# The front stage's output matrices on GpSimd, table pieces between evictions, states and rows earlier, and up-projection weights in pairs of chunks

## The chip, the cores and the metric

The kernel runs one decoder layer on the 8 cores of one Trainium2 chip. Every core runs the same program on its own data: one prompt of 2,048 tokens and 16 short sequences of 8 tokens (128 sample rows), so 2,176 rows of 1,024 channels in 17 tiles of 128 rows. The weights are the same on all cores. The metric is the time of the slowest core in microseconds (us). A core has five instruction queues that work in order and wait for each other through semaphores: TensorE (PE) for matrix products, VectorE (DVE), ScalarE (ACT), GpSimd (POOL) and SyncE (SP). SP only starts transfers (DMA); GpSimd starts transfers and computes.

## The reference

Only the parts that the change touches are written out; the rest of the layer is named in a line.

```
mod = silu(c) @ w_ada + b_ada          # six rows of 1024: shift, scale, gate, twice
h   = rms_norm(x, g1) * (1 + scale_m) + shift_m
z   = h @ w_in                         # columns: S5 input | u | v | gate_a | gate_b
# S5 branch: 32 groups, 64 complex states each
a_bar = exp(lam * dt);  b_bar = (a_bar - 1) / lam * B
h_t   = a_bar * h_(t-1) + b_bar * u_t  # sample rows start at the given state
y     = real(C h) + D * u
# then: GLU of gelu(y); chunked gMLP branch; gated merge
x1  = x + gate_m * (merged @ w_out)
h2  = rms_norm(x1, g2) * (1 + scale_f) + shift_f
f   = (gelu(conv(h2 @ w_up)[gate half]) * conv(...)[value half]) @ w_down
out = rms_norm(x1 + gate_f * f, final_g)
```

## The kernel before, in words

The program is a chain of five stages. Between the first and the second, and where SBUF is given to other tiles, all engines meet at a barrier, so the next stage starts when the slowest engine of the one before is done.

**Front stage** (`stage_front`, 0 to 195.7 us). The recurrence is worked out in chunks of 8 tokens, and this stage builds its matrices. `APr` and `APi` hold powers 0 to 8 of the state factor. VectorE forms `WP` from powers and input weights (`wp_group`, four groups of two powers each: 4 products of 128x512 into `wvt` and 4 sums of 64x512). TensorE turns each power (`la_kc`: 8 transposes into a PSUM region that ScalarE copies to `LA`, then 16 small products into one bank that VectorE masks into `KC`, function `kc`). `LC`, from powers and output weights, is four groups of the same form as `WP` (`lc_group`, lines 558 and 564). `table_angle` and `table` make tables of sine and cosine, 1 MB per group of four: an add and a compare-and-subtract of 128x1024 on VectorE (lines 457 and 577), a sine on ScalarE (line 387), and a store by SP (line 172) to `scr_tab` in device memory, which the next stage reads back. Two tiles `E` hold them, so a new table waits until the store of the one before has landed. `factors` makes the small factor array `F` from which all tables come.

In the same stage each x tile is scaled and turned. ScalarE finds the root mean square (`stats`), VectorE makes a diagonal matrix `dg` of the reciprocals (`diag`), TensorE multiplies x by it (`turn`, eight steps of 512 columns per block of 4 tiles, three PSUM banks in turn), and ScalarE and VectorE take turns to write `hT` with the modulation (`evict`, lines 394 and 591). `modulation` needs the first four pieces of `w_ada` (`mod` on TensorE). `proj` multiplies `hT` by the first 512 columns of `w_in`, and ScalarE copies to `uT` (`u_evict`). `row(j)` computes four further pieces of the modulation rows; GpSimd loads their weights, adds the bias and stores the row. The order on each engine is written out by hand in the lists of calls at the end of each engine's block.

**S5 stage** (`stage_s5`, 195.7 to 313.8 us). VectorE runs eight steps of the scan (lines 1060 to 1093). Each step n needs its table from `scr_tab`, and the sums `la(n)` of TensorE (line 861), which may begin when step n-1 has read its PSUM region (the add on line 1069). Before, SP loads the sample rows' states here, TensorE turns them (line 929), ScalarE copies them to `sT`, and VectorE multiplies them by the eighth power (`states`, lines 1035 to 1042) inside step 0. `past(b)` turns one of four blocks of earlier convolution rows, which all arrive in one tile (`past_gy`). `mod(j)` makes the last modulation rows.

**Mix stage** (to 606.9 us): gMLP branch, GLU and merge. GpSimd and SP load its weights.

**Out stage** (`stage_out`, to 691.8 us): product with `w_out`, residual, second norm. SP loads x again (`xtB`, 7 slots) and two modulation rows spread over 128 partitions (`gs`, `sh`).

**FFN stage** (`stage_ffn`, to the end). The 22 pairs of 128 columns of `w_up` (chunks) are run over tokens 0 to 1023 (part 0), and then over the rest (part 1) with the first half of `w_down`'s products between. GpSimd loads `w_up` in chunks of 128 columns and two transfers each into 4 slots (lines 1158 and 1159), `w_down` in 8 pieces (line 1752) between chunks 2 to 9, and multiplies gate by value (line 1762).

The functions that the change touches, with the line numbers of the profile:

## Time and profile before

| what | value |
|---|---|
| median of 3 runs | 1216.62 us (1213.63 to 1255.02) |
| profiled execution, its own time | 1216.94 us |
| span of its slowest core (core 2) | 1215.4 us |
| spans of the 8 cores | 1188.6 to 1215.4 us |
| busy on core 2 | PE 86%, DVE 63%, ACT 41%, POOL 28% |
| mean granted TensorE clock | 0.928 to 0.938 of full speed |

All rows below are of core 2. A row of the timeline gives start, busy time, engine and line, operation, tiles, and in brackets how long the engine was idle before and for whom it waited. A row ending in x4 merges four instructions. The span leaves out 1.5 us at the ends of the execution.

### The profile page before, as it was taken

How to read it: one execution, taken by the hardware profiler on the slowest of the kernel's cores; microseconds unless marked ns; L12 is line 12 of the kernel's file. 1: busy time of each engine (PE TensorE's matmuls, PEld its weight loads, DVE VectorE, ACT ScalarE, POOL GpSimd, SP SyncE). 2: the span in 40 equal slices, each digit the busy share in tenths (PEclk: the TensorE clock that was granted, in tenths of full speed). 3: DMA queues.
4: the chain of work that ended last, by engine and by line, in shares of the span. 5: the costliest groups of instructions: out<-in, count | busy, mean ns of one | idle time of the engine just before them, and what ended most of it. 6: DMA issues, size and time to landing. Idle time of an engine off the chain costs nothing. (4 is left out here: it accounts for less than half of the span.)

```text
span 1215.4 us, 18949 instructions; the slowest of 8 cores (1188.6 to 1215.4 us)
## 1 busy us (share of the span) xinstructions
PE 1043.8 (86%) x6448; PEld 559.1 (46%) x6544; DVE 765.1 (63%) x1228; ACT 495.6 (41%) x729; POOL 342.0 (28%) x315
## 2 busy tenths in 40 slices
PE   2698743399799989999989699889999999997997
PEld 2576522144556544444444344334444455554443
DVE  5644576879466545555569577557532899997332
ACT  2643431055444434454445354334411555553111
POOL 3000010221410021111002267546322655642222
PEclk9898885578899989999999899999999999999999
DMA  9953256745730073544089999998333866640222
GB/s 156 209 155 54 38 142 139 158 73 104 80 59 1 2 70 40 74 66 48 1 288 251 221 136 132 136 106 82 36 113 112 122 69 64 65 49 17 79 110 98
DMA packets 179499, 120.23 MB, mean 99 GB/s; under 512 B 126404, under 2 KB 163044, under 8 KB 179340
## 3 DMA queue, kind: packets, MB, share of 16 engines
q0 software_dynamic: 148336, 52.47, 40.6%
q1 hardware_dynamic: 31068, 66.53, 17.6%
q8 instruction: 54, 0.88, 0.3%
q14 instruction: 41, 0.34, 0.1%
HBM read 147.28 MB, written 23.61 MB: 141 GB/s over the span
## 5 line engine op out<-in xcount | busy, mean ns | idle before, releaser
L1858 PE MATMUL pp<-hT,gy_region 128*128 128x512 bf16 (+1 forms) x1374 | 309.8, 381 | 13.6 <-DMA gy_region<-w_up 10.0
L1858 PEld LDWEIGHTS pp<-hT,gy_region 128*128 128x128 bf16 x1408 | 136.3, 98 | 178.3 <-issue 19.2
L1870 PE MATMUL pp<-wdn,aT 128*128 128x512 bf16 x733 | 160.8, 379 | 3.2 <-DVEq L2044 2.4
L1762 POOL TENSOR_TENSOR aT<-Cg,Cv 128x1024 bf16<-128x1024 f32 (+1 forms) x44 | 103.3, 2347 | 72.4 <-DVE Cv L1974 40.1
L1870 PEld LDWEIGHTS pp<-wdn,aT 128*128 128x128 bf16 x748 | 73.1, 98 | 90.3 <-issue 2.5
L1158 POOL DMA_DIRECT2D gy_region<-w_up x44 | 41.1, 934 | 166.7 <-DVE xtB L1657 101.3
L1774 POOL TENSOR_TENSOR x1t<-x1t,yt 128x512 f32<-128x512 f32 x34 | 43.0, 1266 | 131.2 <-DVE yt L2011 131.2
L1922 ACT ACTIVATE junk<-x1t 128x1024 bf16<-128x1024 f32 x17 | 18.0, 1056 | 146.2 <-POOL x1t L1774 146.2
L1511 DVE SCALAR_TENSOR_TENSOR tB<-tB,tZ 128x512 f32<-128x512 f32 (+1 forms) x40 | 24.4, 611 | 79.1 <-ACT tZ L1397 79.1
L1895 ACT ACTIVATE Cv<-pp,bcv,wc 128x1024 f32<-128x1024 f32 (+1 forms) x44 | 52.7, 1198 | 52.6 <-PE pp L1858 52.4
L1895 ACT ACTIVATE Cg<-pp,bcv,wc 128x1024 f32<-128x1024 f32 (+1 forms) x44 | 52.8, 1201 | 49.5 <-PE pp L1858 49.4
L1329 PE MATMUL pp<-hT,wga 128*128 128x512 bf16 (+1 forms) x315 | 66.3, 352 | 4.8 <-DMA wyb<-w_gm_out 4.4
L1344 PE MATMUL pp<-hT,wgb 128*128 128x512 bf16 (+1 forms) x313 | 64.5, 346 | 0.4
L1615 PE MATMUL pp<-wo_gated,mergedT 128*128 128x512 bf16 x249 | 58.2, 384 | 2.1 <-PEq L1222 1.6
L2011 DVE TENSOR_TENSOR yt<-pp,gf_bc 128x512 f32<-128x512 f32 x34 | 23.4, 688 | 55.1 <-PE pp L1870 52.7
L1911 ACT ACTIVATE Cg<-Cg 128x1024 f32<-128x1024 f32 (+1 forms) x44 | 46.2, 1049 | 21.7 <-DVE Cg L1974 20.4
L861 PE MATMUL pp<-uT,LA 32*128 32x272 bf16 x256 | 26.9, 389 | 29.9 <-PEq L46 25.1
L1965 DVE SCALAR_TENSOR_TENSOR Cg<-pp,wc,Cg 128x1023 f32<-128x1023 f32 x22 | 28.2, 1282 | 38.6 <-ACT Cg L1895 38.6
L1329 PEld LDWEIGHTS pp<-hT,wga 128*128 128x128 bf16 x320 | 29.1, 99 | 35.6 <-issue 6.2
L1393 ACT ACTIVATE tA<-pp 128x512 f32<-128x512 f32 (+1 forms) x40 | 21.3, 532 | 56.2 <-PE pp L1329 56.2
L1344 PEld LDWEIGHTS pp<-hT,wgb 128*128 128x128 bf16 x320 | 29.0, 98 | 30.2
L284 PE MATMUL pp<-dg,xt 128*128 128x128 f32 x256 | 34.9, 296 | 5.9 <-DVE dg L585 5.9
(326 smaller groups left out, 1884.7 us busy)
## 6 DMA issues: line engine op xcount, KB each, us to landing
gy_region<-w_up POOLq DMA_DIRECT2D x88, 256.0 KB, 5.8
xt<-x SPq DMA_DIRECT2D x17, 512.0 KB, 8.5
xtB<-x SPq DMA_DIRECT2D x17, 512.0 KB, 8.0
x_scratch<-xtB SPq DMA_DIRECT2D x17, 512.0 KB, 9.7
x1t<-x_scratch SPq DMA_DIRECT2D x17, 512.0 KB, 3.2
y<-x1t SPq DMA_DIRECT2D x17, 512.0 KB, 2.6
wad<-w_ada POOLq DMA_DIRECT2D x8, 1024.0 KB, 12.7
wdn<-w_down POOLq DMA_DIRECT2D x8, 704.0 KB, 23.7
```

The lines of the kernel that those rows point to most:

```text
L284: ins = e.matmul(pb[g % 3][:, tt * 128:(tt + 1) * 128], xt[t % NX][:, k * 128:(k + 1) * 128], dg[t % NX][:], start=True, stop=True)
L1158: e.dma_start(out=K.wu[n % K.NW][:, :, 0, :], in_=cw(K.wup[:, i * 128:(i + 1) * 128])).then_inc(K.s_wu[n % K.NW], 16)
L1329: ins = e.matmul(pb[0][:, 0:tn], wga[r][:, k, :], hT[:, k, t0:t0 + tn], start=(k == 0), stop=(k == 7))
L1344: ins = e.matmul(pb[1][:, 0:tn], wgb[r][:, k, :], hT[:, k, t0:t0 + tn], start=(k == 0), stop=(k == 7))
L1615: ins = e.matmul(pb[2 * (t % 2) + h], mergedT[:, k, t * 128:(t + 1) * 128], w[:, k, h * 512:(h + 1) * 512], start=(k == 0), stop=(k == 7))
L1762: e.tensor_tensor(aT[:, i, 0:m], Cg[n % 2][:, 0:m], Cv[n % 2][:, 0:m], ALU.mult).then_inc(s_at, 1)
L1774: e.tensor_tensor(x1t[m % 2][:, sl], x1t[m % 2][:, sl], yt[:, sl], ALU.add).then_inc(s_yr, 1)
L1858: ins = e.matmul(ps[:, c0:c0 + n_], W[:, k, half, :], h2T[:, k, t0 + c0:t0 + c0 + n_], start=(k == 0), stop=(k == 7))
L1870: ins = e.matmul(ps[:, h * 512:(h + 1) * 512], aT[:, kc, loc:loc + 128], wdn[:, kc, h * 512:(h + 1) * 512], start=(kc == 0), stop=(kc == 21))
L1895: e.activation(C[:, 0:m], pp[at[un] % 4][:, halo:halo + m], AF.Identity, bias=bcv[:, c:c + 1], scale=wc[:, c, 2:3]).then_inc(s_tap, 1)
L1911: e.activation(Cg[n % 2][:, 0:m], Cg[n % 2][:, 0:m], AF.Gelu_apprx_tanh).then_inc(s_ge, 1)
L1965: e.scalar_tensor_tensor(C[:, 1:NA], ps[:, 0:NA - 1], wc[:, c, 1:2], C[:, 1:NA], ALU.mult, ALU.add).then_inc(s_t1, 1)
```

## The change

1. GpSimd computes the four `LC` groups, in the unused last quarter of `hT`: one before it asks for `wU`, the others inside the first three rounds of its row loop. VectorE's `lc_group` is gone. Both engines' `evict(3)` wait for all four.
2. VectorE's third `WP` group stands ahead of `modulation`. The table factors are cut into four pieces between and after the evictions of block 2, and the first table into four in block 3. Later tables use x slots in place of `E`, so none waits for a store.
3. ScalarE's `stats` stand between the copies of `u_evict`. Diagonals have 4 buffers instead of 8 and are made ahead of `kc(4)` and `kc(6)`.
4. The states are loaded, turned and multiplied in the front stage. `row(j)` stands one block earlier on TensorE and ScalarE.
5. In the S5 stage `past(b)` stands later, and `la(2)` ahead of `mod(4)`.
6. The first four x tiles and one pair of modulation rows of the out stage are loaded during the mix stage, and x has 11 slots.
7. `w_up` is loaded in 11 pairs of chunks (256 columns) into 2 slots of twice the size, and `w_down`'s pieces follow every second chunk.

```diff
-        dg = [mk("dg%d" % i, [128, 128]) for i in range(NX)]
+        dg = [mk("dg%d" % i, [128, 128]) for i in range(4)]
...
+        ktmp = E[1][:, 0:512].rearrange("p (q c) -> p q c", q=4)
+        EB = [E] + [[xt[2 * i + 1], xt[2 * i + 2]] for i in range(3)]
+        stn = [E[i][0:32, :] for i in range(2)]
...
+                for h in range(2):
+                    e.dma_start(out=stn[h][0:16, :], in_=K.sre[:, h * 1024:(h + 1) * 1024]).then_inc(s_st, 16)
+                    e.dma_start(out=stn[h][16:32, :], in_=K.sim[:, h * 1024:(h + 1) * 1024]).then_inc(s_st, 16)
...
+                steps = 0
+
+                def lc_group(jg):
+                    nonlocal steps
+                    if jg:
+                        e.wait_ge(s_lcd, 4 * jg)
+                    lv = [hT[:, 2 * i:2 * i + 2, 1536:2048].bitcast(F32).rearrange("p s (a b) -> p s a b", a=16) for i in range(4)]
+                    for i, (A_, C_) in enumerate(((APr, CTr), (APi, CTi), (APr, nCTi), (APi, CTr))):
+                        e.tensor_tensor(lv[i], p2(A_, 2 * jg + 1), w2(C_[:]), ALU.mult).then_inc(s_lc, 1)
+                    steps += 4
+                    for ri in range(2):
+                        for gi in range(2):
+                            sl = slice(gi * 64, (gi + 1) * 64)
+                            e.wait_ge(s_lc, steps)
+                            if ri or gi:
+                                e.wait_ge(s_lcd, 4 * jg + 2 * ri + gi)
+                            e.tensor_tensor(K.LC[sl, 2 * jg:2 * jg + 2, ri, :, gi * 16:(gi + 1) * 16], lv[2 * ri][sl], lv[2 * ri + 1][sl], ALU.subtract).then_inc(s_lcd, 1)
+                e.wait_ge(s_lcz, 1)
+                e.wait_ge(s_CT, 10)
+                e.wait_ge(s_wc, 4)
+                e.wait_ge(s_ap, 1)
+                lc_group(0)
                 e.wait_ge(s_mps, 3)
...
                         e.wait_ge(s_rrow, j)
+                    if j < 3:
+                        lc_group(j + 1)
                     e.dma_start(out=rbad[:], in_=K.bada.rearrange("(o n) -> o n", o=1)[:, cs].to_broadcast([17, 512])).then_inc(s_rb, 16)
+                    e.wait_ge(s_lcd, 4 * min(j + 2, 4))
...
+                        if q == 0 and b < 4:
+                            e.wait_ge(s_rev, b + 1)
+                        if b == 0 and q == 1:
+                            e.wait_ge(s_sT, 1)
...
                 turn(0)
+                states_turn()
                 la_kc(2)
                 la_kc(3)
+                row(0)
                 turn(1)
                 proj(0)
-                row(0, 0)
+                row(1)
                 la_kc(4)
                 la_kc(5)
                 turn(2)
                 proj(1)
-                row(1, 1)
+                row(2)
                 la_kc(6)
                 la_kc(7)
                 turn(3)
                 proj(2)
-                row(2, 2)
+                row(3)
                 turn_sample()
                 proj(3)
                 proj(4)
-                row(3, 4)
...
+                    if b == 3:
+                        e.wait_ge(s_lcd, 16)
...
+                def u_evict(b, tiles=()):
                     t0, tn = TBS[b]
                     for q in range(4):
+                        stats(tiles[q:q + 1])
...
+                def table_quarter(qq, i):
+
+                    ti = i % 2
+                    f16 = F[:, 0, 4 * qq:4 * qq + 4, :].unsqueeze(3).to_broadcast([128, 4, 16, 16])
+                    f1 = F[:, 1 + ti, 4 * qq:4 * qq + 4, :].unsqueeze(2).to_broadcast([128, 4, 16, 16])
+                    if i < 2:
+                        if qq and ti == 0:
+                            e.wait_ge(s_tr, 32)
+                        tt(EB[qq][ti][:].rearrange("p (a b c) -> p a b c", b=16, c=16), f16, f1, ALU.add)
+                    else:
+                        e.wait_ge(s_v, n - 1 + ti)
+                        e.scalar_tensor_tensor(EB[qq][ti][:], EB[qq][ti][:], 1.0, EB[qq][ti][:], ALU.is_ge, ALU.subtract).then_inc(s_ta, 1)
...
-                    if t >= NX:
-                        e.wait_ge(s_tr, 8 * ((t - NX) // 4 + 1))
+                    if t >= 4:
+                        e.wait_ge(s_tr, 8 * (t // 4))
...
+                        if quarter and k > 1:
+                            quarter(k // 2 - 1)
...
-                frac(ph2[:, 1, :], phB[:], phI[:])
+                wp_group(2)
                 modulation()
...
+                def factor_quarter(i):
                     ixb = ix[:].unsqueeze(1).to_broadcast([128, 16, 16])
-                    tt(F[:, 0], ph2[:, 1, :].unsqueeze(2).to_broadcast([128, 16, 16]), ixb, ALU.mult)
-                    tt(F[:, 1], ph2[:, 0, :].unsqueeze(2).to_broadcast([128, 16, 16]), ixb, ALU.mult)
-                    ts(F[:, 2], F[:, 1], 0.75, None, ALU.add)
-                    ts(F[:, 1], F[:, 1], 0.5, None, ALU.add)
-                    frac(Ff, FB, FI)
+                    if i == 0:
+                        frac(ph2[:, 1, :], phB[:], phI[:])
+                        tt(F[:, 0], ph2[:, 1, :].unsqueeze(2).to_broadcast([128, 16, 16]), ixb, ALU.mult)
+                    elif i == 1:
+                        tt(F[:, 1], ph2[:, 0, :].unsqueeze(2).to_broadcast([128, 16, 16]), ixb, ALU.mult)
+                        ts(F[:, 2], F[:, 1], 0.75, None, ALU.add)
+                        ts(F[:, 1], F[:, 1], 0.5, None, ALU.add)
+                    elif i == 2:
+                        cp(FI, Ff)
+                        cp(FB, FI)
+                    else:
+                        tt(Ff, Ff, FB, ALU.subtract)
+                        ts(FB, Ff, 0.0, 1.0, ALU.is_lt, ALU.mult)
+                        tt(Ff, Ff, FB, ALU.add)
...
-                wp_group(2)
+                wp_group(3)
+                states()
+                for t in range(8, 12):
+                    diag(t)
                 kc(4)
                 kc(5)
-                for t in range(8, 12):
+                evict(2, factor_quarter)
+                for t in range(12, 16):
                     diag(t)
-                evict(2)
-                wp_group(3)
-                factors()
                 kc(6)
                 kc(7)
-                for t in range(12, 16):
-                    diag(t)
-                evict(3)
+                e.wait_ge(s_kc, 12)
+                evict(3, lambda i: table_quarter(0, i))
                 diag(16)
-                table_angle(0)
-                lc_group(0)
+                table_angle(1)
                 sample()
-                table_angle(1)
-                lc_group(1)
                 table_angle(2)
-                lc_group(2)
                 table_angle(3)
-                lc_group(3)
...
-                turn_begins()
-                for pr in range(16):
-                    ins = e.transpose(pb[7][:, pr * 32:(pr + 1) * 32], stp[:, pr * 128:(pr + 1) * 128], ident[0:32, 0:32])
-                ins.then_inc(s_tps, 1)
                 la(1)
-                past(0)
+                la(2)
                 mod(4)
-                la(2)
-                past(1)
                 y(0, range(3))
                 la(3)
+                past(0)
                 y(0, range(3, 8))
...
+def out_buffers(nc, K):
+    K.x_p = [at(nc, "x_early%d" % i, [128, D], F32, PRE_AT + 4096 * i) for i in range(3)] + [at(nc, "x_early3", [128, D], F32, CONST_AT)]
+    K.gs_p = at(nc, "gs2_early", [128, D], F32, WST_AT)
+    K.sh_p = at(nc, "sh2_early", [128, D], F32, WST_AT + 4096)
+    K.s_xp = [K.sem("o_x_slot%d" % i) for i in range(4)]
+    K.s_obc = K.sem("o_mod_bc_in0")
...
-    K.NW = 4
-    K.wu = [K.gyR[:, i * 2048:(i + 1) * 2048].rearrange("p (k g c) -> p k g c", k=8, g=2) for i in range(K.NW)]
+    K.NW = 2
...
+    def load_wu(e, d):
+        i = d % 11
+        e.dma_start(out=K.wu[d % K.NW][:, :, 0, :], in_=cw(K.wup[:, i * 256:(i + 1) * 256])).then_inc(K.s_wu[d % K.NW], 16)
+        e.dma_start(out=K.wu[d % K.NW][:, :, 1, :], in_=cw(K.wup[:, DFF + i * 256:DFF + (i + 1) * 256])).then_inc(K.s_wu[d % K.NW], 16)
...
+            e.wait_ge(s_yg, 17)
+            for t in range(3):
+                e.dma_start(out=K.x_p[t][:], in_=K.x[t * 128:(t + 1) * 128, :]).then_inc(K.s_xp[t], 16)
+            e.wait_ge(s_wos, 7)
+            e.wait_ge(s_wo, 7)
+            e.dma_start(out=K.gs_p[:], in_=K.modrow[0:1, 2048 + 2 * D:2048 + 3 * D].to_broadcast([128, D])).then_inc(K.s_obc, 16)
+            e.wait_ge(s_wos, 8)
+            e.wait_ge(s_wo, 8)
+            e.dma_start(out=K.sh_p[:], in_=K.modrow[0:1, 2048 + D:2048 + 2 * D].to_broadcast([128, D])).then_inc(K.s_obc, 16)
+            e.dma_start(out=K.x_p[3][:], in_=K.x[384:512, :]).then_inc(K.s_xp[3], 16)
...
-        NX = 7
-        sh = [mk("sh2_bc%d" % i, [128, D]) for i in range(2)]
-        gs = [mk("gs2_bc%d" % i, [128, D]) for i in range(2)]
-        xt = [mk("xtB%d" % i, [128, D]) for i in range(NX)]
+        NX = 11
...
+                def load_up(d):
+                    part, i = divmod(2 * (d - NW) + 1, 22)
                     e.wait_ge(s_ps, n_up[("up", part, i, "v" if part == 0 else "s")])
-                    K.load_wu(e, n)
+                    K.load_wu(e, d)
...
                 for i in range(22):
-                    load_up(i + NW)
-                    if 2 <= i < 10:
-                        load_wdn(i - 2)
+                    if i % 2:
+                        load_up(i // 2 + NW)
+                    if i % 2 == 0 and 2 <= i < 18:
+                        load_wdn(i // 2 - 1)
```

GpSimd's queue in the front stage, behind the second pair of `w_ada` loads. Before:

```order
L192 DMA wad<-w_in 128x8x512 [waits p_mod_psum]
L198 DMA wad<-w_ada 128x8x512 [waits p_mod_psum]
L201 DMA bada_row<-b_ada 17x512
L204 TENSOR_TENSOR mod_row<-mod_row,bada_row 17x512 [waits r_evict,r_bada_in]
L206 DMA mod_rows<-mod_row 17x512 [waits r_row]
L198 DMA wad<-w_ada 128x8x512 [waits r_psum]
```

Changed:

```order
L206 TENSOR_TENSOR hT<-APr,CTr 128x2x256 [waits p_LC_zeroed,p_C_turned,p_columns,p_powers]
L206 TENSOR_TENSOR hT<-APi,CTi 128x2x256
L206 TENSOR_TENSOR hT<-APr,nCTi 128x2x256
L206 TENSOR_TENSOR hT<-APi,CTr 128x2x256
L214 TENSOR_TENSOR LC<-hT 64x2x16x16 [waits p_LC_step]
L214 TENSOR_TENSOR LC<-hT 64x2x16x16 [waits p_LC_step,p_LC_group] x3
L221 DMA wad<-w_in 128x8x512 [waits p_mod_psum]
L227 DMA wad<-w_ada 128x8x512 [waits p_mod_psum]
```

Eight instructions of a group now stand ahead of the load of `wU`, and eight more behind each of the first three row loads.

VectorE's queue from the first row masked in `kc(1)` to the first diagonal. Before:

```order
L543 TENSOR_TENSOR KC<-pp,bm 128x4x128
L474 CAST phI<-ph 128x16
L474 CAST phB<-phI 128x16
L457 TENSOR_TENSOR ph<-ph,phB 128x16
L467 TENSOR_SCALAR phB<-ph 128x16
L457 TENSOR_TENSOR ph<-ph,phB 128x16
L508 TENSOR_TENSOR modT<-pp,bg 128x272
```

Changed:

```order
L587 TENSOR_TENSOR KC<-pp,bm 128x4x128
L567 TENSOR_TENSOR wvt<-APr,pastT 128x512
L567 TENSOR_TENSOR wvt<-APi,pastT 128x512
L567 TENSOR_TENSOR wvt<-APr,pastT 128x512
L567 TENSOR_TENSOR wvt<-APi,pastT 128x512
L573 TENSOR_TENSOR gy_region<-wvt 64x2x16x16 x4
L552 TENSOR_TENSOR modT<-pp,bg 128x272
```

A group of `WP` takes the place of five small steps, right ahead of the modulation on which the first turn waits.

TensorE's queue at the head of the S5 stage (`LA` rows are `la(n)`, 32 matmuls each). Before:

```order
L861 MATMUL pp<-uT,LA 128x272 x32
L929 MATMUL pp<-ident,st_mod_rows 128x32 x16
L861 MATMUL pp<-uT,LA 128x272 x32
L884 MATMUL pp<-ident,past_gy 128x32 x11
L871 MATMUL pp<-wadB,cT 17x512 x8
L861 MATMUL pp<-uT,LA 128x272 x32
L884 MATMUL pp<-ident,past_gy 128x32 x11
L907 MATMUL pp<-uT,KC 128x272
```

Changed:

```order
L920 MATMUL pp<-uT,LA 128x272 x96
L930 MATMUL pp<-wadB,cT 17x512 x8
L966 MATMUL pp<-uT,KC 128x272
L972 MATMUL pp<-HS,LC 32x272 x8
L966 MATMUL pp<-uT,KC 128x272 x2
L972 MATMUL pp<-HS,LC 32x272 x8
L966 MATMUL pp<-uT,KC 128x272 x3
L972 MATMUL pp<-HS,LC 32x272 x8
L920 MATMUL pp<-uT,LA 128x272 x32
L943 MATMUL pp<-ident,past_gy 128x32 x11
```

The turn of the states is gone from here, and the first `past` stands behind the fourth `la`.

## Rows read from the trace of the kernel before

**Rows 1.** Busy us (count) of PE, PEld, DVE, ACT, POOL; clock, DMA share, GB/s.

```profile
162.00:195.70 33.70, 3.23 (x8) 0.96 (x8) 29.09 (x35) 7.54 (x8) 2.16 (x2) 0.62 0.37 114
```

**Rows 2.** Timeline, end of the front stage and start of the S5 stage.

```profile
191.20 2.91 DVE L564 TENSOR_TENSOR LC<-wvt 64x512 bf16<-64x512 f32 x4
...
195.75 3.81 PE L861 MATMUL pp<-uT,LA 32*128 32x272 bf16 x32 [25.11 <-PEq L46]
```

**Rows 3.** Groups by line and shape, 0 to 200 us: count, busy us, mean ns.

```profile
L457 DVE TENSOR_TENSOR E<-F 128x1024 f32<-128x1024 f32 x8 | 9.8, 1224 | 6.2 <-DMA scr_tab<-E 5.7
L577 DVE SCALAR_TENSOR_TENSOR E<-E 128x1024 f32<-128x1024 f32 x8 | 9.4, 1218 | 0.0
L523 DVE TENSOR_TENSOR wvt<-APr,pastT 128x512 f32<-128x512 f32 x8 | 5.5, 686 | 0.2
```

**Rows 4.** The page's transfers: count, KB each, median us to landing.

```profile
wad<-w_ada POOLq DMA_DIRECT2D x8, 1024.0 KB, 12.7
```

**Rows 5.** The same list over the whole run, the tables' stores.

```profile
scr_tab<-E SPq DMA_DIRECT2D x8, 512.0 KB, 2.8
```

**Rows 6.** Timeline, TensorE ahead of the turn of block 2, and up to that of block 3.

```profile
94.60 1.51 PE L237 MATMUL pp<-ident,gy_region 128*128 128x128 f32 x8 [4.62 <-ACT LA L382]
...
110.28 6.85 PE L311 MATMUL pp<-hT,wad 128*128 128x512 bf16 x31
...
119.83 1.95 PE L244 MATMUL pp<-CP,gy_region 128*128 128x128 f32 x16
...
133.49 8.11 PE L284 MATMUL pp<-dg,xt 128*128 128x128 f32 x64 [1.41 <-DVE dg L585]
```

**Rows 7.** Timeline, from the columns' copy to the first turn.

```profile
35.54 0.21 ACT L405 COPY bgl<-pp 128x16 f32<-128x16 f32 x1
...
40.62 2.91 DVE L529 TENSOR_TENSOR gy_region<-wvt 64x512 f32<-64x512 f32 x4
...
52.86 0.44 DVE L508 TENSOR_TENSOR modT<-pp,bg 128x272 f32<-128x272 f32 x1 [3.96 <-PE pp L227]
...
54.33 8.96 PE L284 MATMUL pp<-dg,xt 128*128 128x128 f32 x64 [1.65 <-DVE dg L585]
```

**Rows 8.** Timeline, VectorE and GpSimd at work at once.

```profile
169.93 3.85 DVE L564 TENSOR_TENSOR LC<-wvt 64x512 bf16<-64x512 f32 x4
...
171.57 1.66 POOL L204 TENSOR_TENSOR mod_row<-mod_row,bada_row 17x512 f32<-17x512 f32 x1 [16.58 <-ACT mod_row L416]
...
706.21 2.36 POOL L1762 TENSOR_TENSOR aT<-Cg,Cv 128x1024 bf16<-128x1024 f32 x1 [2.96 <-DVE Cv L1968]
707.35 1.28 DVE L1968 SCALAR_TENSOR_TENSOR Cg<-pp,wc,Cg 128x1022 f32<-128x1022 f32 x1
```

**Rows 9.** The page's costliest groups, GpSimd's residual add.

```profile
L1774 POOL TENSOR_TENSOR x1t<-x1t,yt 128x512 f32<-128x512 f32 x34 | 43.0, 1266 | 131.2 <-DVE yt L2011 131.2
```

**Rows 10.** Waits of the S5 stage: us in total, times, longest.

```profile
PE pp L884 <- DMA past_gy<-scv: 17.4, 1, 17.4
DVE P_pair L1060 <- PE pp L861: 11.7, 2, 10.6
```

**Rows 11.** Timeline, VectorE in step 0 of the scan.

```profile
201.36 1.21 DVE L1061 TENSOR_TENSOR Q_pair<-pp,E 128x1024 f32<-128x1024 f32 x1
...
208.28 0.21 DVE L1069 TENSOR_TENSOR fin_s<-fin_s,pp 128x64 f32<-128x64 f32 x1
```

**Rows 12.** Timeline, VectorE at the head of the out stage.

```profile
611.57 1.29 DVE L1657 TENSOR_TENSOR xtB<-pp,xtB 128x512 f32<-128x512 f32 x2 [4.54 <-DMA xtB<-x]
...
617.90 0.16 DVE L1669 RECIPROCAL rs_all<-rs_all 128x1 f32<-128x1 f32 x1 [2.98 <-DMA sh_bc<-mod_rows]
```

**Rows 13.** Waits of the run, TensorE for up-projection weights.

```profile
PE pp L1858 <- DMA gy_region<-w_up: 10.0, 5, 2.7
```

**Rows 14.** Time to landing: `w_up` from 803 to 866 us, then `w_down`.

```profile
DMA to landing us min/median/max: 4.2/5.0/6.1
...
DMA to landing us min/median/max: 11.4/23.7/31.0
```

More of the change, by code:

```diff
@@ L421, in _ @@
                 evict(0)
+                e.wait_ge(s_tst, 1)
+                e.copy(K.sT[:].rearrange("p a r n -> p (a r n)"), pb[7]).then_inc(s_sT, 1)
                 la(2)
                 la(3)
+                row(0)
                 evict(1)
-                u_evict(0)
-                row(0)
-                stats(range(8, 12))
+                u_evict(0, range(8, 12))
+                row(1)
                 la(4)
@@ L430, in _ @@
                 evict(2)
-                u_evict(1)
-                row(1)
-                stats(range(12, 16))
+                u_evict(1, range(12, 16))
+                row(2)
                 la(6)
@@ L436, in _ @@
                 evict(3)
-                stats(range(16, 17))
-                u_evict(2)
-                row(2)
+                u_evict(2, range(16, 17))
+                row(3)
                 table(0)
                 u_evict(3)
+                table(1)
                 u_evict(4)
-                table(1)
-                row(3)
                 table(2)
@@ new lines, in states, with a8 @@
+                    e.wait_ge(s_sT, 1)
+                    t1, t2, t3, t4 = (wvt[:, i * 256:(i + 1) * 256].rearrange("p (a n) -> p a n", n=16) for i in range(4))
+                    def a8(i):
+                        return K.small[:, i, :].unsqueeze(2).to_broadcast([128, 16, 16])
+                    e.tensor_tensor(t1, K.sT[:, :, 0, :], a8(2), ALU.mult).then_inc(s_v, 1)
+                    e.tensor_tensor(t2, K.sT[:, :, 1, :], a8(1), ALU.mult).then_inc(s_v, 1)
+                    e.tensor_tensor(t3, K.sT[:, :, 1, :], a8(2), ALU.mult).then_inc(s_v, 1)
@@ L941, in _ @@
                 fin_rows(0)
-                past(2)
+                past(1)
                 y(1, range(3))
@@ L956, in _ @@
                 fin_rows(2)
+                past(3)
                 e.wait_ge(s_hs0, 4)
@@ L1007, in _ @@
                 fin_rows(1)
-                past(3)
+                past(2)
                 y(2)
@@ L1011, in _ @@
                 fin_rows(2)
+                past(3)
                 y(3)
```

163 lines of the change are left out of this document (65 added, 98 removed).

## The prediction, made before the changed kernel was timed

> **What bounds the kernel now.** I read the head of the page first: the slowest core's span is 1215.4 us and its execution's own time 1216.9, which is 0.3 above the median of the runs shown, so the sum made against it needs no correction. The views of busy time by stage and the timeline at the stage limits came next. Each stage ends at a meeting of all engines, so a saved microsecond counts only on the engine that ends its stage.
>
> The front stage ends with VectorE. In its last 33.7 us VectorE is busy for 29.1, TensorE for 3.2 and GpSimd for 2.2 [rows 1]. The rest is tables, `LC` groups and a wait for a table's store. The last sums of `LC` end at 191.2 + 2.9 = 194.1, and TensorE starts on the S5 stage at 195.75 [rows 2], 1.6 later. Ahead of that tail TensorE leads: it goes from turn to product to turn, and the view of its timeline shows two stalls: 4.62 for `LA` in front of block 2, and 1.41 for a diagonal at block 3 [rows 6].
>
> In the S5 stage VectorE's scan leads. The waits list two that others cause: TensorE stands 17.4 us for the convolution rows, and VectorE in turn 10.6 for the sums behind that [rows 10]. In the FFN stage TensorE leads, and waits 10.0 us in five pieces for `w_up` [rows 13].
>
> **The change, part by part.**
>
> *Front stage.* I walk the leading engine through the new order, from the first turn, which starts at 54.33 now [rows 7].
>
> First the cost. GpSimd's group 0 can start when the columns are copied, at 35.54 + 0.21 = 35.75 [rows 7], just as VectorE makes the second `WP` group. No trace row shows GpSimd on 128x512 products here, so I take its residual add of the same size, 1.27 us [rows 9], for all eight instructions. What it does to VectorE is the unknown. One GpSimd add inside four VectorE sums made them 3.85 instead of 2.91 (0.94 more), and took 1.66 itself [rows 2, 8]. Against that, a VectorE operation that reads one operand from PSUM kept its 1.28 beside a GpSimd product [rows 8]. `WP` and tables have both operands in SBUF, so I take 0.94 for each GpSimd instruction: 8 x 0.94 = 7.5. The `WP` group that ends at 40.62 + 2.91 = 43.5 [rows 7] ends at 51.0.
>
> The Trainium skill, "SBUF — State Buffer", section "Who interferes with whom", states more: a VectorE instruction with two SBUF inputs and a GpSimd instruction that reads SBUF shut each other out for a whole instruction. By that rule each would cost VectorE the full 1.27, 2.6 us more for group 0 and some 4 in all, so about 1171 in place of 1167; the trace agrees that there is a hold but has it at 0.94.
>
> Then VectorE has to mask `kc(1)` (TensorE needs about 5 us of turns and products ahead of it; to about 57), make the third `WP` group (4 x 0.69 [rows 3] + 2.9 [rows 2] = 5.7, with about 3 to 4 for collisions with group 1), and only then the modulation: about 66, where it was 52.86 [rows 7]. Its weights landed before that, so the wait of 3.96 is swallowed. Turn 0 starts at about 67, **13 later**.
>
> From there TensorE's chain, at its prices of today: a turn 8.1 [rows 6] to 9.0 [rows 7] and 2 for the last eviction, a product 6.9, a modulation row with the eight transposes behind it 119.83 − 117.13 = 2.7, so the row about 1.9 [rows 6], a pair of `la_kc` about 6 without stalls (two of 1.1 + 1.95, by the row at 119.83 and its transposes). The two pairs take 12 to 13 today, since ScalarE's `stats` and VectorE's diagonals stand ahead; the new order takes both away. So: turn 0 to 78, states 1, pair 6, row 2, turn 1 from 87 to 98, with the wait for a row's weights of 1 MB (12.7 to land [rows 4]) 1 more; product and row to 108; pair 6; turn 2 from 114 to 124; product, row and pair to 136 to 139; turn 3 to 147; product and row to 156; the sample turn and VectorE's evictions to 158.5. Here I keep the smaller ends, since ScalarE's part is lighter, except for 1 us.
>
> What is left for VectorE behind that: tables 2 and 3, each two of 1.22 + 1.22 [rows 3], so 4.9 per table, 9.8 in all, to 168.5. Four groups of `LC`, 10.9 us of VectorE and more, are gone from the tail, the first two tables lie between evictions, and the wait of 5.7 for a store [rows 3] goes, since each table has its own tiles. Last sine 1.15, store 2.8 [rows 5], barrier 1.6 [rows 2]: **the S5 stage starts at about 174 instead of 195.75, −22**.
>
> Bounds. If GpSimd doesn't hold VectorE at all, turn 0 starts some 8 earlier, collisions later go too, and the stage ends near 159, −37. If GpSimd works at 2.35 per instruction, the price of its larger product [rows 8], group 0 takes 19, `wU` and each `wad` are asked for that much later, and the rows, whose weights wait behind, stop TensorE: about 193, −3. I take 1.27 and 0.94 since size and type are those of the rows.
>
> *S5 stage.* In step 0 the second large operation ends at 201.36 + 1.2 = 202.6, and the step's last add comes at 208.28 [rows 11], though without the states' turn and product only small steps (0.3) lie between: −5.4. `past(0)` behind `la(3)` frees VectorE of the 10.6 [rows 10]; the rows need until then what they need now, but land while the scan works through its first steps. I count −10.3, and 0.8 for the other short wait: together **−16**. The bounds are −18 (all) and −5 (the states alone, if `mod(4)`'s weights or the table of step 1 are late next). Step n+1's sums still start when step n has been read, so `la(2)` earlier costs nothing.
>
> *Mix stage.* It gains four loads of x (512 KB each) and two of rows, behind the last weight loads. Its bound is TensorE, and nothing there waits for these queues: 0.
>
> *Out stage.* VectorE waits 4.54 for x at the head and then 2.98 for a row [rows 12]. Both sets are there beforehand: −4, bounds −3 to −7, since the norm's own chain from the mix stage's last tile stays.
>
> *FFN.* A chunk of 128 columns takes 6.9, a pair 13.8. Two slots hold four chunks as before, but a pair's slot is free only when its second chunk is done, so a load has one pair's time, 13.8, to land. The small loads land in 5.0 when alone, up to 6.1, and `w_down`'s piece needs 23.7 when it shares with them, up to 31.0 [rows 14]. Pairs carry twice the bytes: about 10 alone. And `w_down` is asked for every second chunk, half the rate, so the sum of bytes per pair fits. I take −8 of the 10.0 [rows 13], since another core, waiting less there, becomes the last; bounds 0 and −10.
>
> Sum: −22 −16 −4 −8 = −50, so 1216.9 − 50 = **1167**. The rest of GpSimd's work and SP's order change nothing: GpSimd is busy for 28% of the run.
>
> **Rivals.**
>
> *B. GpSimd does not hold VectorE.* For: the 1.28 beside a product [rows 8]. Against: 3.85 with 1.66 [rows 8]. The front stage gives −37: 1217 − 37 − 16 − 4 − 8 = 1152.
>
> *C. GpSimd is slow.* Its products of two broadcast operands and its 64-partition sums cost 2.35 each. Against: 1.27 for a plain add [rows 9]. The front stage gives −3: 1217 − 3 − 28 = 1186.
>
> *E. The gains go into the next waits.* In the front stage the rows' weights (12.7 [rows 4]) come late, and in S5 another table, `mod(4)` or the convolution rows; front −3, S5 −6, `w_up` −3, out −4: 1201. Against: TensorE stood 25.1 us at the stage limit [rows 2], so the front stage has room.
>
> *D. Slower: pairs of `w_up` are late.* Place: TensorE in the FFN stage, the first eight pairs, in which `w_down` loads too. If a pair lands in the 23.7 of today's `w_down` pieces [rows 14], it is 23.7 − 13.8 = 9.9 late each time, 8 x 9.9 = 79. Against the 50 less the 8 of this term: 1217 − 42 + 79 = 1254. It decides from a landing of 13.8 + 42 / 8 = 19 us. Against: alone a double load is some 10, and `w_down`'s rate is halved.
>
> **How the numbers follow.** A, the forecast, 0.60; B 0.14; C 0.13; E 0.09; D 0.04. The terms' own bounds move A from about 1157 to 1177. The range has to take in B's 1152 with its spread and C's 1186, which leaves out E and D, 0.13, and the tails: 1146 to 1192. A measurement of this kernel can tell 2% from no change, that is below 1192.3 or above 1240.9. A, B and C are faster, 0.87; E is within, 0.09; D slower, 0.04.
>
> **What would show it.** Turn 0 at 67 (B: 59; C: beyond 70); a group of GpSimd's eight at 10 to 13 us with VectorE's sums near it lengthened; no stall of 4.6 or 1.4 ahead of turns 2 and 3; table 3's last store before 173 and S5's first `la` at 174; step 0 without its hole, and no wait of TensorE for `past_gy` or of VectorE for sums above 1 us; no wait for `sh` or x at the head of the out stage; no wait for `w_up` above 1 us. The prediction is wrong if TensorE stands before a row of the front stage for GpSimd, or if `w_up` pairs land in over 14 us.

## The result, and the profile after

| | before | changed |
|---|---|---|
| median of 4 executions, us | 1233.24 (1213.63 to 1255.02) | 1189.65 (1174.81 to 1273.43) |
| profiled execution, own time | 1216.94 | 1175.69 |
| ratio of the undisturbed executions | 1 | **0.9672**, 95% interval 0.9618 to 0.9725 |

Executions in which a die ran at a lower clock lift both medians; the ratio leaves them out. The changed kernel is 3.3% faster: 41 us from profile to profile, where 50 were forecast. The table compares the two profiles by stage, each number the mean over the 8 cores of the start of TensorE's first instruction there.

| stage | before | changed | difference of the stage | forecast |
|---|---|---|---|---|
| first turn starts | 54.5 | 65.0 | +10.5 | +13 |
| front, to the first `la` | 194.8 | 178.4 | −16.4 | −22 |
| S5 and mix, to the first product with `w_out` | 604.5 | 574.1 | −14.0 | −16 |
| out | 688.0 | 654.5 | −3.1 | −4 |
| FFN, to the core's end | 1206.3 | 1167.7 | −5.1 | −8 |

The stages add up to 38.6 in the mean of the cores. The slowest core lay 9.1 above that mean before (1215.4 against 1206.3) and lies 6.4 above it now, and this narrower spread gives the other 2.7 of the 41. It was core 2 before; now it is another one, as the view of the cores shows (span, mean granted TensorE clock):

```profile
core 2: 1170.1 us, clock 0.940
...
core 6: 1174.1 us, clock 0.937
```

Core 6 took 1188.6 before, the shortest span of all.

**Front stage.** The rows of VectorE in the timeline (core 2, as all that follow unless a core is named) answer to [rows 7]:

```profile
41.80 1.75 DVE L567 TENSOR_TENSOR wvt<-APr,pastT 128x512 f32<-128x512 f32 x1
43.47 1.76 DVE L567 TENSOR_TENSOR wvt<-APi,pastT 128x512 f32<-128x512 f32 x1
45.15 4.94 DVE L573 TENSOR_TENSOR gy_region<-wvt 64x512 f32<-64x512 f32 x4
...
57.63 5.07 DVE L573 TENSOR_TENSOR gy_region<-wvt 64x512 f32<-64x512 f32 x4
62.74 0.44 DVE L552 TENSOR_TENSOR modT<-pp,bg 128x272 f32<-128x272 f32 x1
...
63.96 1.15 DVE L637 TENSOR_SCALAR dg<-ident,rs_all 128x128 f32<-128x128 f32 x1
...
93.30 0.81 DVE L647 TENSOR_SCALAR hT<-pp,modT 128x512 bf16<-128x512 f32 x1 [0.97 <-PE pp L316]
```

and GpSimd's beside them:

```profile
38.35 1.51 POOL L206 TENSOR_TENSOR hT<-APr,nCTi 128x512 f32<-128x512 f32 x1
...
41.47 6.56 POOL L214 TENSOR_TENSOR LC<-hT 64x512 bf16<-64x512 f32 x4
...
92.47 1.06 POOL L206 TENSOR_TENSOR hT<-APi,CTi 128x512 f32<-128x512 f32 x1
```

A `WP` product took 0.69 alone [rows 3] and takes 1.75 beside GpSimd: 1.06 more, which is just what a GpSimd product takes beside an eviction from PSUM (the row at 92.47). The second group ends at 45.15 + 4.94 = 50.1 (forecast 51.0), and turn 0 starts at 65.3 (forecast 67). The diagonal's product, one SBUF operand, also goes from 0.29 to 1.15. So on these rows the hold has the size that the Trainium skill states ("SBUF — State Buffer", section "Who interferes with whom": one waits for the other's whole instruction). Not every instruction of GpSimd costs that much: VectorE's rows beside group 0 are 7.1 longer than the same rows before, 0.89 for each of the eight, so the 0.94 of the forecast was right for the group.

The end of the stage is where the forecast failed. VectorE (line 605), ScalarE and TensorE there:

```profile
166.84 2.35 DVE L605 SCALAR_TENSOR_TENSOR xt<-xt 128x1024 f32<-128x1024 f32 x2
...
167.29 0.42 ACT L445 CAST uT<-pp 128x128 bf16<-128x128 f32 x2
...
169.00 4.26 ACT L429 ACTIVATE xt<-xt,nhalf 128x1024 f32<-128x1024 f32 x4
...
178.49 3.81 PE L920 MATMUL pp<-uT,LA 32*128 32x272 bf16 x32 [9.75 <-PEq L46]
```

VectorE ends at 169.2, within a microsecond of the 168.5 of the forecast. But ScalarE has four sines still to do: table 2's two had been ready since 164.4 and stood behind the copies of `proj(4)`, so the last sine ends at 173.3, 4.1 behind VectorE and not 1.15. The last store lands 4.0 after it is asked for, and 1.2 later the S5 stage starts, at 178.5.

Core 2 hides one more cost. On four other cores TensorE stands for `kc(4)`, which VectorE masks late while GpSimd computes a group: 10.1, 8.3, 3.9 and 3.7. The largest, on core 1:

```profile
PE pp L276 <- DVE KC L587: 10.1, 1, 10.1
```

**S5 stage.** The hole of step 0 is gone and `la(3)` no longer stands behind a turn of convolution rows. What is left is the wait for table 0, on core 2 longer than the 4.3 of before; in the mean of the cores it is 4.95 against 4.75. On five cores TensorE still waits 1.1 to 4.1 for convolution rows, but VectorE no longer waits for sums.

```profile
184.40 1.23 DVE L1096 TENSOR_TENSOR P_pair<-pp,E 128x1024 f32<-128x1024 f32 x1 [5.75 <-DMA E<-scr_tab]
```

**Out stage and FFN.** Neither x nor rows are waited for at the head (the first residual add, now of `x_early`, waits for TensorE). TensorE has no wait for `w_up` on any core. The transfers from 740 to 800 us (`w_up` in pairs), from 803 to 866, and the row of `w_down` on the page, which is core 6's:

```profile
DMA to landing us min/median/max: 5.7/7.2/8.7
...
DMA to landing us min/median/max: 6.0/6.8/7.7
...
wdn<-w_down POOLq DMA_DIRECT2D x8, 704.0 KB, 9.5
```

### The profile page after: what moved, and what is told of

The parts are those of the page before. It is cut to its first block and busy times, and to the rows that moved or that the text cites. A ratio compares the mean times of both kernels' runs of the same rounds, so it can differ in the third digit from the quotient of the medians.

```text
span 1174.1 us, 18893 instructions; the slowest of 8 cores (1160.9 to 1174.1 us)
## 1 busy us (share of the span) xinstructions
PE 1044.4 (89%) x6448; PEld 561.2 (48%) x6544; DVE 762.8 (65%) x1196; ACT 496.2 (42%) x729; POOL 342.9 (29%) x303
## 5 line engine op out<-in xcount | busy, mean ns | idle before, releaser
L1660 PE MATMUL pp<-wo_gated,mergedT 128*128 128x512 bf16 x249 | 58.8, 387 | 2.3 <-PEq L1262 2.0
L1198 POOL DMA_DIRECT2D gy_region<-w_up x22 | 20.5, 933 | 129.8 <-DVE xtB L1702 94.3
L1443 ACT ACTIVATE tA<-pp 128x512 f32<-128x512 f32 (+1 forms) x40 | 21.3, 532 | 55.9 <-PE pp L1379 55.9
```

Of the source, the lines that this page charges most:

```text
L1660: ins = e.matmul(pb[2 * (t % 2) + h], mergedT[:, k, t * 128:(t + 1) * 128], w[:, k, h * 512:(h + 1) * 512], start=(k == 0), stop=(k == 7))
```

## The experiments

All edits are to the changed kernel. "Mean" is over the cores of the profiled execution.

### ScalarE's last sines in another order

```diff
-                u_evict(3)
-                table(1)
-                u_evict(4)
-                table(2)
+                u_evict(3, sines=(2, 3))
+                table(2)
+                u_evict(4)
                 table(3)
```

> The changed kernel with ScalarE's last sines in another order: table 1's two sines stand between the copies of proj(3), table 2's ahead of the copies of proj(4), so only table 3's two stand behind the last copy. Theory S (ScalarE ends the front stage: its last four sines run in a row from 169.0 to 173.3, though VectorE had table 2 ready at 164.4): the last sine ends about 2.2 earlier, the S5 stage starts 2.2 earlier on every core (mean of the cores 176.2 instead of 178.4), total -2. Rival V (VectorE's tables, which end at 169.2, and the stores alone set it, as the prediction had it): less than 0.5.

Ratio 0.9649 (0.9612 to 0.9685), not to be told from 0.9672. The stages tell more:

```profile
169.08 2.35 DVE L611 SCALAR_TENSOR_TENSOR xt<-xt 128x1024 f32<-128x1024 f32 x2
...
171.24 2.19 ACT L429 ACTIVATE xt<-xt,nhalf 128x1024 f32<-128x1024 f32 x2
```

The last sine ends 173.43 − 171.43 = 2.0 behind VectorE, where it was 4.1. The S5 stage starts at 177.2 in the mean, 1.2 earlier, with a first turn that was 0.7 later in this execution: 1.9 from turn to stage. That is near the 2.2 of theory S, and too small to show in the total.

### GpSimd's groups 0 and 1 behind the first step of turn 0

```diff
-                lc_group(0)
                 e.wait_ge(s_mps, 3)
...
+                    if j == 0:
+                        e.wait_ge(s_tr, 1)
+                        lc_group(0)
                     if j < 3:
                         lc_group(j + 1)
```

(The load of the row's bias, not shown, now stands ahead of the groups.)

> The changed kernel with GpSimd's LC groups 0 and 1 moved to behind the load of the first row's weights and behind the first step of turn 0, where VectorE reads PSUM. Theory H (the hold of about 1 us for each GpSimd instruction put turn 0 from 54.3 to 65.3, and TensorE carries the delay through the front stage): the second WP group is back at 43.5, turn 0 starts at 54 to 56 on core 2, VectorE's WP products take 0.69 again instead of 1.4 to 1.8, the S5 stage starts 8 to 10 earlier (168.5 to 170.5 mean), total -9. Rival W (the row weights, 1 MB each with 13 us to land, become late, and TensorE stands before row(0) or row(1)): turn 0 just as early, but S5 at most 3 earlier.

Turn 0 at 57.5 in the mean (7.5 earlier), the S5 stage at 174.4, 4.0 earlier; ratio 0.9618 (0.9584 to 0.9651). So the hold had made turn 0 late, but half of that was lost again, and not to the row weights of rival W. Core 4:

```profile
74.39 0.46 PE L318 MATMUL pp<-dg,xt 128*128 128x128 f32 x2 [0.94 <-DVE dg L639]
...
97.92 5.09 DVE L639 TENSOR_SCALAR dg<-ident,rs_all 128x128 f32<-128x128 f32 x1
...
98.81 1.08 POOL L206 TENSOR_TENSOR hT<-APr,CTr 128x512 f32<-128x512 f32 x1
...
101.86 1.06 POOL L206 TENSOR_TENSOR hT<-APi,CTr 128x512 f32<-128x512 f32 x1
...
106.55 3.75 PE L278 MATMUL pp<-CP,gy_region 128*128 128x128 f32 x16 [8.73 <-DVE KC L589]
```

The groups hold VectorE wherever they stand: group 1 the diagonals of block 1, group 2 the last `WP` group (2.3 longer), group 3 the diagonals of block 2, so that TensorE waits 8.7 for `kc(4)` to be masked. One of those diagonals took 5.09 where it takes 0.29: it ended only behind the fourth of GpSimd's four products, which follow each other without a gap. Seven of the eight cores have such a row (4.55 to 5.22), and so have cores 1 and 3 of the changed kernel (4.57 and 4.97). A hold can thus be longer than the one instruction of the rule quoted above, and here the measurement decides; why this instruction did not get in between two products is not shown.

### All four groups back on VectorE

```diff
-                    if j < 3:
-                        lc_group(j + 1)
...
+                lc_group(0)
                 table_angle(1)
                 sample()
+                e.wait_ge(s_smp, 4)
+                lc_group(1)
                 table_angle(2)
+                lc_group(2)
                 table_angle(3)
+                lc_group(3)
```

> The changed kernel with the four LC groups back on VectorE between and behind the tables, as before the change; all else as changed. Theory H: turn 0 starts at 54 to 56, TensorE's part ends 10 earlier, but VectorE's tail is 4 x 5.3 = 21 longer: S5 stage at 184 to 187 mean against 178.4, total +6 to +8 on the changed kernel. So the move to GpSimd is worth about 7 of the 16 that the front stage gained, and the rest is the other moves. Rival M (the move to GpSimd is the whole gain of the front stage): S5 stage at 192 or later, total +14 or more. Rival N (it gains nothing, the hold eats it): within 2.

Theory H and rival M had even the sign wrong, rival N was nearest, and this is the run that taught most. The S5 stage starts at **173.7** in the mean, 4.7 earlier than with the groups on GpSimd. The changed kernel and the five later runs that keep its front stage start it at 178.4 to 179.9 in the mean, so this difference is clear. The ratio, 0.9625 (0.9587 to 0.9663), cannot be told from 0.9672. TensorE's last product and VectorE's last sums of the stage:

```profile
150.54 1.86 PE L320 MATMUL pp<-hT,wad 128*128 128x128 bf16 x16 [1.63 <-ACT uT L418]
...
169.16 2.90 DVE L594 TENSOR_TENSOR LC<-wvt 64x512 bf16<-64x512 f32 x4
```

TensorE is done at 152.4, where it ended at 168.7 in the changed kernel: GpSimd's work cost the leading chain 16, of which 5 lie ahead of turn 0 on this core. VectorE's tail holds 21 more work, but starts so much earlier that it ends at 172.1 instead of 169.2; and since a group needs no sine or store, the S5 stage follows 1.7 later instead of 9. VectorE's busy time in the front stage of core 2 (count in brackets), first with the groups on GpSimd, then on VectorE:

```profile
0.00:178.50 178.50, 116.89 (x208) 0.89 0.63 136
...
0.00:173.70 173.70, 118.34 (x240) 0.89 0.66 140
```

In the mean of the cores that is 117.0 and 117.5, and 20.9 of the 117.5 are the groups themselves. So with the groups on GpSimd VectorE's other instructions were 20.4 longer: the hold took back all that the move saved, 0.64 for each of GpSimd's 32 instructions against the 0.65 that a step takes VectorE itself. What remained was the place: the hold lies ahead of the turns, where TensorE waits for VectorE, and the groups had lain in the tail. The move to GpSimd made the front stage slower; its gain (21.1 from 194.8 to 173.7) came from the other moves, and how much from which no run shows.

### Table 0 alone at the head of the S5 stage

```diff
                 tables(0)
+                past_in(0)
+                e.wait_ge(s_tab[0], 16)
                 tables(1)
-                past_in(0)
```

> The changed kernel with SP in the S5 stage loading table 0 and then the first convolution rows alone, and table 1 only once table 0 has landed. Theory Q (VectorE's first wait of the stage, 3.9 to 6.7 us by core, is table 0 sharing the transfers with table 1, 512 KB of weights and rows): it lands 2 to 3 earlier, the scan and the total are 2 shorter. Rival F (the time from the issue to landing is fixed cost, or the scan is caught up by a later wait): 0, with the wait the same or a new one behind.

Ratio 0.9688 (0.9641 to 0.9735). The wait on core 2 is 4.7, on core 4 it stays at 4.8, and on cores 1 and 5 a second wait for a table came up. In all, the cores wait 5.3 for tables in the mean, where it was 4.95. Rival F: the mean of the ends is 1167.8 against 1167.7. Sharing is at most 1 us of core 2's wait.

### The FFN's loads as before

```diff
-    K.NW = 2
+    K.NW = 4
...
-                    if i % 2:
-                        load_up(i // 2 + NW)
-                    if i % 2 == 0 and 2 <= i < 18:
-                        load_wdn(i // 2 - 1)
+                    load_up(i + NW)
+                    if 2 <= i < 10:
+                        load_wdn(i - 2)
```

> The changed kernel with w_up and w_down loaded in the FFN stage as before the change: single chunks into 4 slots, w_down's pieces between chunks 2 to 9. Theory P (the change gains in the FFN what each core had waited for w_up, 1.7 to 10.0 us, 5.2 in the mean): TensorE waits again for w_up, 2 to 10 us by core, and the time from the stage's first matmul to the end is 5 longer in the mean of the cores; total +5 on the changed kernel. Rival X (the FFN gained something else, such as the clock or the x tiles): the waits are back but the stage is within 1.

The waits for `w_up` are back, 3.1 to 7.6 by core, 5.5 in the mean. The FFN stage takes 519.6 in the mean against 513.2: 6.4 longer. The ratio, 0.972 (0.9688 to 0.9752), lies on the side that theory P has, but its interval overlaps that of the changed kernel; the stage and the waits show the effect, the total does not.

### Pairs, with `w_down` dense

```diff
-                    if i % 2 == 0 and 2 <= i < 18:
-                        load_wdn(i // 2 - 1)
+                    if 2 <= i < 10:
+                        load_wdn(i - 2)
```

> The changed kernel with the pair loads kept, but w_down's eight pieces between chunks 2 to 9 again. Theory B (the bytes asked for at once set the landing, so the spreading of w_down is what frees the pairs): pairs land at over 14 us while w_down loads, TensorE waits for w_up about 5 to 10 us in up to 4 pieces, total +5. Rival G (the larger transfers of 512 KB with longer rows are what helps): no wait above 1 us and the same time.

Waits for `w_up` of 4.3 to 10.0 by core, 7.2 in the mean, the largest on core 7:

```profile
PE pp L1904 <- DMA gy_region<-w_up: 10.0, 3, 3.4
```

On core 2 the pairs land in 15.7 (12.0 to 19.8) from 685 to 740 us, while `w_down` loads:

```profile
DMA to landing us min/median/max: 12.0/15.7/19.8
```

The stage takes 521.5, 8.3 longer; ratio 0.970 (0.9678 to 0.9722), again not to be told from 0.9672 by itself. So pairs alone gain nothing, and the spreading of `w_down` is what frees them. Of rival G nothing is left, and theory B is right in the landing and in the waits. No run spreads `w_down` beside the single loads, so whether the pairs are needed at all stays open.

### `past(0)` ahead of `la(3)`

```diff
                 la(1)
-                la(2)
+                past(0)
                 mod(4)
+                la(2)
...
                 la(3)
-                past(0)
```

> The changed kernel with the first turn of convolution rows ahead of mod(4) and the third la again, as before the change. Theory C (the rows land late and everything behind them on TensorE's queue waits, VectorE's scan too): TensorE stands about 5 to 8 us for past_gy, VectorE's scan waits 5 to 10 for sums, and the S5 stage is 5 to 10 longer, total +7. Rival L (with the states gone, step 0 is early and the rows land before TensorE asks for them, so the order no longer matters): less than 1.

Ratio 0.9629 (0.9607 to 0.9651); from the first `la` to the out stage 394.5 against 395.7. No loss. So `past(0)` was not the turn at which TensorE had stood. The timeline of the kernel before shows which one it was (SP's queue, then TensorE):

```profile
226.30 0.52 SPq L769 DMA_DIRECT2D E<-scr_tab  x1
226.87 2.71 SPq L789 DMA_DIRECT2D bsp<-gm_b_sp  x4
229.67 1.21 SPq L772 DMA_DIRECT2D past_gy<-scv  x1
...
240.50 1.35 PE L884 MATMUL pp<-ident,past_gy 32*128 32x32 f32 x11 [17.39 <-DMA past_gy<-scv]
```

The wait is in front of the **second** turn, whose rows SP asks for only at 229.67, behind table 3 and four small loads.

### All `past` turns back

```diff
-                past(0)
                 y(0, range(3, 8))
                 mod(5)
                 la(4)
                 fin_rows(0)
-                past(1)
+                past(2)
...
-                    if n in (4, 5, 7):
-                        b = {4: 1, 5: 2, 7: 3}[n]
+                    if n in (3, 4, 6):
+                        b = {3: 1, 4: 2, 6: 3}[n]
```

(`past(0)` and `past(1)` stand ahead of `la(3)` then.)

> The changed kernel with all four turns of convolution rows where they stood before the change: past(0) and past(1) both ahead of la(3), and the load of rows 1 behind the load of table 3. The run that put only past(0) back changed nothing (S5 start to out stage 394.5 us against 395.7). Theory C2 (the 17.4 us of TensorE's wait, and the 10.6 of VectorE's, belonged to past(1): SP asks for its rows only behind table 3 and four small loads, at 229.7, and they land at 240.3): TensorE waits for past_gy 15 to 18 us again, VectorE 9 to 11 for sums of step 3, the S5 stage is 10 longer in the mean, total +10. Rival L2 (the states' move removed the wait, whatever the order): less than 2.

```profile
PE pp L943 <- DMA past_gy<-scv: 10.2, 1, 10.2
DVE P_pair L1095 <- PE pp L920: 9.3, 2, 8.1
...
PE pp L943 <- DMA past_gy<-scv: 15.8, 1, 15.8
DVE P_pair L1095 <- PE pp L920: 13.2, 2, 11.8
```

These are the waits of cores 2 and 4. Both of [rows 10] are back, 10.2 to 15.9 by core for TensorE; S5 and mix take 403.2, 7.5 longer, where theory C2 had 10. The ratio, 0.9779 (0.9691 to 0.9866), has too wide an interval to tell it from 0.9672. Rival L2 falls. The run moves the turns and the load of the rows together, so the share of each stays open.

### A front stage planned from this

GpSimd keeps group 0 alone, from the second turn on; VectorE does group 1 in its gap behind block 2, group 2 ahead of the sample rows, group 3 last; the third `WP` group goes between the evictions of block 0; sines as in the first run. VectorE's part:

```diff
-                wp_group(2)
                 modulation()
...
-                evict(0)
+                evict(0, lambda i: wp_quarter(2, i))
...
                 evict(2, factor_quarter)
+                lc_dve(1)
...
                 table_angle(1)
+                lc_dve(2)
                 sample()
                 table_angle(2)
                 table_angle(3)
+                lc_dve(3)
```

> A front stage planned by what the first four runs showed. Each GpSimd instruction beside VectorE operations on two SBUF operands costs VectorE about 1 us, more than the 0.66 that VectorE needs for the same step itself. So GpSimd keeps only group 0, from the second turn on, where VectorE reads PSUM; VectorE computes group 1 in its gap behind the factors of block 2, group 2 ahead of the sample rows, group 3 last, behind the tables, whose sines and stores then lie beside it. The third WP group is cut into four pieces between the evictions of block 0, so the modulation comes first. GpSimd asks for the next row's weights ahead of the bias. ScalarE's sines stand as in the first of these runs. Theory H (the leading chain is TensorE's up to proj(4), then VectorE's tables, and the gaps hold these pieces): turn 0 at 54 to 56, TensorE's last product of the stage at 145 to 150, S5 stage at 159 to 162 in the mean of the cores (173.7 with all groups on VectorE in its tail, 178.4 changed), total 1160 on the scale where the changed kernel has 1175. Rival Z (the pieces between evictions delay the turns, as TensorE has only three PSUM banks ahead): turn 0 longer by 3 to 5, S5 stage at 166 or later.

Ratio **0.9523** (0.9494 to 0.9552), 1161.55 us. Turn 0 at 55.2, the S5 stage at 163.3 in the mean, 15.1 earlier than in the changed kernel, just outside the 159 to 162 expected. TensorE's last product ends at 155.1 on core 0, not by 150: group 0 held the last `WP` group again, and TensorE waited 3.63 for `kc(4)`, and the copies of `proj(4)` stood behind table 2's sines for 3.53.

### The same, with the third `WP` group in one piece

```diff
-                modulation()
+                wp_group(2)
+                modulation()
...
-                evict(0, lambda i: wp_quarter(2, i))
+                evict(0)
```

(Against the run before.)

> The planned front stage of the run before, but with the third WP group in one piece ahead of the modulation, as the change has it. Theory H: turn 0 starts at 54 to 60 by core, 57.5 in the mean (the run with the third group in pieces: 55.2), and the S5 stage 2 to 3 later than that run's 163.3, total +2. Rival Z2 (turn 0 in pieces is longer by the same): within 0.5.

Ratio 0.955 (0.9514 to 0.9586); turn 0 at 55.9, the S5 stage at 164.0: 0.7 later. Both theories missed: turn 0 did not go back to 57.5. Its start varies by more than that from core to core (53.3 to 58.8 here), so what the pieces are worth stays open below 2 us.

### The states' products into VectorE's gap

```diff
-                states()
                 for t in range(8, 12):
                     diag(t)
                 kc(4)
+                states()
                 kc(5)
```

(Against the planned front stage with the third `WP` group in pieces.)

> The planned front stage with the products of the states moved behind kc(4), into the 3.3 us in which VectorE waited for TensorE, so that the diagonals of block 2 and kc(4) come 3 earlier. Theory H (TensorE's wait of 3.63 for kc(4) in front of kc(5)'s products is on the path to the stage's end): that wait goes, turn 2 and all behind it are 3 to 3.5 earlier, S5 stage at 160 in the mean, total -3 against the run at 1161.5. Rival A (the end is set by VectorE's own sum of work from block 2 on): less than 1.

Ratio **0.9478** (0.9448 to 0.9508), 1152.01 us, whose interval just overlaps that of 0.9523; the S5 stage at 159.4, 3.9 earlier, as theory H has it. TensorE's wait for `kc(4)` fell to 1.20 (core 1):

```profile
95.62 2.02 PE L279 MATMUL pp<-CP,gy_region 128*128 128x128 f32 x16 [1.20 <-DVE KC L620]
...
159.63 3.81 PE L974 MATMUL pp<-uT,LA 32*128 32x272 bf16 x32 [7.75 <-PEq L46]
```

Against the changed kernel that is 0.9478 / 0.9672 = 0.98, both measured against the kernel before, in separate sets of runs. It is the fastest version here.

## Why the prediction was right or wrong

- **GpSimd's group 0 makes turn 0 13 later:** right in mechanism; 10.5 in the mean, 11.0 on core 2. The hold of group 0 was sized right (7.1 for 7.5); `kc(1)` was masked 2.4 earlier than forecast, and the third `WP` group took 7.5 where some 9 were allowed.
- **TensorE's walk from turn 0:** right on core 2, in part by luck. The sample's evictions end at 159.7 on core 2 (forecast 158.5). The stalls of [rows 6] are gone. The turns 1, 2 and 3 start at 87.2, 113.8 and 139.7 on core 2, for 87, 114 and 139; a wait of 2.77 for a row's weights (1 was allowed) and one of 2.38 for an eviction are inside. GpSimd's groups 2 and 3 were booked with no hold at all; on core 2 what they cost lay beside the wait for the row's weights, while on four other cores TensorE stood 3.7 to 10.1 for `kc(4)`.
- **VectorE ends at 168.5:** right, 169.2.
- **"Last sine 1.15, store 2.8, barrier 1.6":** this step failed. The three were 5.55 and took 9.3: ScalarE had four sines to do behind its copies, 4.1; the store took 4.0, the barrier 1.2. That is 3.8 of the 4.5 between 174 and 178.5, and the first run gave 2 back.
- **The front stage's sign by part:** the forecast booked VectorE's 10.9 of `LC` as a gain and the hold as its price, and never summed the two against each other over all four groups. This failed too: it booked some 11 us of hold (7.5 and 3 to 4) for groups 0 and 1 and none for the others, where VectorE was held for 20.4 in all. The third run did the sum: GpSimd's groups lose 4.7.
- **S5, −16:** the states' part was read right: step 0 is 5.65 shorter on core 2 (forecast 5.4), though no run takes this move out alone. The second part had the wrong instruction and was too large. I named `past(0)`; the wait was `past(1)`'s, and putting the turns back costs 7.5, not 10.3. The stage with mix gained 14.0.
- **Out, −4:** 3.1 in the mean, 5.0 on core 2. Right in size; no run takes these loads out alone.
- **FFN, −8:** over-sized. The two FFN runs show that the stage gains what TensorE no longer waits; the wait was 5.2 in the mean of the cores before, and the gain 5.1. I took it from the slowest core and let 2 of it go. The core that ends last now is core 6, which had waited 1.7, so between the slowest cores only a part of the 10.0 can count.
- **Rivals:** B (no hold) falls with the 1.75 beside 0.69; C (2.35) with 1.06 to 1.6 for GpSimd's instructions; D with pairs that land in 7.2 and would need 19 (with `w_down` dense they took 15.7). E as priced did not come, though its kind (a next wait, here for sines) is what cut the front's gain.

So by the table the sum was too large by 6 in the front stage (some 4 of them its last step), 3 in the FFN, 2 in S5 and 1 in the out stage, some 11 in all. That only 9 are missing between the slowest cores is luck: nothing in the forecast says that they would lie closer to the mean.

## What to carry to other kernels

Before a step is moved to GpSimd to relieve VectorE, compare what VectorE pays for it in hold with what it pays to do it: here up to 1.06 for an instruction, and 0.64 in the mean, against 0.65. So the move can pay only where VectorE reads PSUM or idles, and it loses where the hold falls ahead of what the leading engine waits for. Putting VectorE's own work into its gaps gave more. When a stage's leading engine is shortened, walk all engines that follow it to the barrier, in their own queue order. And a wait is read together with the instruction's start in the timeline: the views by line add up several instructions of one line, and the load that is late may be another's.

## What the runs showed of the hardware that I had not expected

- A diagonal's product with one SBUF operand (128x128, 0.29) also takes 1.15 to 1.23 beside GpSimd's instructions, and up to 5.22 beside four products in a row; evictions from PSUM keep their 0.81 (the row at 93.30).
- Transfers of 512 KB land in 6.8 us on core 2 where those of 256 KB took 5.0 [rows 14]. The median differs by core, 6.8 to 9.7 against 4.8 to 5.7: twice the bytes for 1.5 times the time in the mean. With `w_down` spread they stay at 7.2 on core 2, while its own pieces fall from 23.7 to 9.5.
- Within one execution the first turn's start varies by 5.5 us from core to core (53.3 to 58.8), so effects of 2 us in that stage have to be read over all cores.
